# First-head prologue on raw features: six projections ahead of the token norm, in a one-core hybrid block

### What does this kernel compute?

```python
def rmsnorm(x, g):
    y = x * lax.rsqrt(jnp.mean(x * x, axis=-1, keepdims=True) + EPS)
    return y * g

h = rmsnorm(x, norm1_g)                       # x: (1, 512, 1024)
hg_q, hg_f, hg_i, hg_g, ... = split(h @ w_in) # 1024 columns each, 128 per head
log_f = log(lb + (1 - lb) * sigmoid(hg_f))
o_hg = hgrn2_scan(silu(hg_q), log_f, hg_i)    # 8 heads of 128
y_hg = rmsnorm(o_hg, hg_norm_g) * silu(hg_g)
```

### What does the change do?

The features also arrive already turned (`xt`), and the change takes the first projections from those, before any norm: `yh`/`yl` are the rounded part and remainder of feature times gain. All four slabs of head 0 and the F and Q slabs of head 1 are projected from them; the token factor, which belongs to a column of the output, is put on as the result leaves its bank (`raw_out`). The factors reach all partitions by a matmul of ones with four diagonal blocks (`rs_diag`, into b7, kept as `rs_all`). The turning on TensorE goes away. The normed `hh`/`hl`, which the other slabs read from the G slab of head 1 on, are made by VectorE and ScalarE (`normed`, `normed_hi`, `normed_lo`) between the scan preparations of head 0. The remainders of slabs 0 to 2 are made by VectorE; G and I have banks of their own. Fifteen matmuls on a zeroed tile run ahead of the first slab. The order of loads becomes: slab 0, features, slab 1, tokens, slabs 2 and 3, table. The removed lines are those of the kernel above.

```diff
+            def features_in(i):
+
+                at = slice((0, 2, 4)[i], (2, 4, 8)[i])
+                sp.dma_start(xT[:, at, :], xt[:, at, :]).then_inc(S[f"f_in{i}"], 16)
+
+            def tokens_in(i):
+
+                sp.dma_start(xs[:, 2 * i:2 * i + 2, :], x.rearrange("a (b p) d -> p (a b) d", p=P)[:, 2 * i:2 * i + 2, :]
+                             ).then_inc(S[f"x_in{i}"], 16)
+
+            load(0, 0, 0)
+            for i in range(3):
+                features_in(i)
+            load(1, 1, 0)
+            tokens_in(0)
+            tokens_in(1)
+            load(2, 2, 0)
+            load(3, 3, 0)
+            sp.dma_start(oneh[0:64, :], onehot_d[0:64, :]).then_inc(S["onehot_in"], 16)
...
+            pool.wait_ge(S["slab_hi"], 4)
+            slab_lo(3)
...
             def project(j0, it=None, k=0, src=(hh, hl), n=KT, base=0, t0=None, first=True, last=True,
-                        ready=(), order=(), lo=None, late=None):
+                        ready=(), order=(), lo=None, late=None, own=None):
 
                 t0 = j0 if t0 is None else t0
-                bank, s = acc[t0 % 2], j0 % 4
+                bank, s = acc[t0 % 2] if own is None else own, j0 % 4
                 pe.wait_ge(S["slab_split"], lin(2 * (j0 + 1), it, 2 * k) if lo is None else lo)
-                if first:
+                if first and own is None:
                     wait(pe, acc_free[t0 % 2], lin(t0 // 2, it, k // 2))
...
+            pe.wait_ge(S["zero_set"], 2)
+            for _ in range(WARM):
+                mm(blk(b5, 0), spare[:, :], spare[:, :], start=True, stop=True)
+
+            for f in range(KT):
+                project(J_HG + HG_F, src=(yh, yl), order=(f,), first=f == 0, last=f == KT - 1,
+                        ready=[(S["raw_hi"], f + 1)], late=(S["raw_lo"], f + 1), lo=1 if f < KT // 2 else 2)
+            for f in range(KT):
+                project(J_HG + HG_Q, src=(yh, yl), order=(f,), first=f == 0, last=f == KT - 1, lo=3 if f < KT // 2 else 4)
+            for f in range(KT):
+                project(J_HG + HG_G, src=(yh, yl), order=(f,), first=f == 0, last=f == KT - 1, lo=5 if f < KT // 2 else 6,
+                        own=b2)
+                if f == 1:
+                    pe.wait_ge(S["ident_in"], 16)
+                    for b in range(NB):
+                        pe.wait_ge(S["pro_d"], b + 1)
+                        ins = mm(blk(b7, b), ones, rs_diag[:, b, :], start=True, stop=True)
+                    ins.then_inc(S["pro_b"], 1)
+            project(J_HG + HG_I, src=(yh, yl), own=b3)
             pe.wait_ge(S["params_in"], 16)
             pe.wait_ge(S["onehot_in"], 16)
-                mm(acc[1][32 * c:32 * c + AT_HEADS, :], par[0:64, PAR["rel"]:PAR["rel"] + AT_HEADS],
+                mm(b6[32 * c:32 * c + AT_HEADS, :], par[0:64, PAR["rel"]:PAR["rel"] + AT_HEADS],
                    oneh[0:64, c * T:(c + 1) * T], start=True, stop=True).then_inc(S["wb_mm"], 1)
...
                 j0 = J_HG + 4 * (p if it is not None else u)
+                start = it is None and u == 0
+                src = (yh, yl) if start and part < HG_G else (hh, hl)
                 if part == 0:
-                    project(j, it, 8)
+                    project(j, it, 8, src=src)
                 else:
-                    project(j, it, 8, order=range(4), last=False)
+                    project(j, it, 8, src=src, order=range(4), last=False,
+                            ready=[(S["nrm_lo"], f + 1) for f in range(4)] if start and part == HG_G else ())
                     hg_half(2 * part, u, p, j0, it)
-                    project(j, it, 8, order=range(4, 8), first=False)
+                    project(j, it, 8, src=src, order=range(4, 8), first=False,
+                            ready=[(S["nrm_lo"], f + 5) for f in range(4)] if start and part == HG_G else ())
                 hg_half(2 * part + 1, u, p, j0, it)
...
+            def token_factors(b):
+
+                act.wait_ge(S[f"x_in{b // 2}"], 16)
+                A(xq[:, b, :], xs[:, b, :], ACT.Square, accum_out=x_ss[:, 0, b:b + 1]).then_inc(S["pro_rs"], 1)
+                if b == NB - 1:
+                    ss, rs = x_ss[:, 0, :], x_ss[:, 1, :]
+                    act.wait_ge(S["pro_rs"], NB)
+                    A(rs, ss, ACT.Ln, scale=1.0 / D, bias=EPS).then_inc(S["pro_rs"], 1)
+                    act.wait_ge(S["pro_rs"], NB + 1)
+                    A(rs, rs, ACT.Exp, scale=-0.5).then_inc(S["pro_rs"], 1)
+
+            def normed_hi(f):
+
+                act.wait_ge(S["nrm_t"], f + 1)
+                A(hh[:, f, :], (b4, b5)[f % 2][:, :], ACT.Copy).then_inc(S["nrm_hi"], 1)
...
+            def raw_in():
+
+                first_hi(0)
                 act.wait_ge(S["params_in"], 16)
                 for f in range(KT):
+                    act.wait_ge(S[f"f_in{min(f // 2, 2)}"], 16)
+                    A(yh[:, f, :], xT[:, f, :], ACT.Identity, scale=pc("norm1", f)).then_inc(S["raw_hi"], 1)
+                first_hi(1)
                 act.wait_ge(S["lb_step"], 1)
                 A(lbt[:, 1, :], lbt[:, 0, :], ACT.Exp).then_inc(S["lb_step"], 1)
+                token_factors(0)
+                token_factors(1)
+                token_factors(2)
+                first_hi(2)
+                token_factors(3)
+                act.dma_start(con[:, K_BD:N_CONST], const_d[:, K_BD:]).then_inc(S["masks_in"], 16)
+                act.wait_ge(S["pro_b"], 1)
+                A(rs_all[:, :], b7[:, :], ACT.Copy).then_inc(S["pro_rs"], 1)
+                first_hi(3)
...
+                    if start:
+                        for f in range(5, KT):
+                            normed_hi(f)
+                        slab_hi(J_HG + HG_I + 3)
...
             hg_sigmoid(0, unit[0], J_HG, None)
-            copy_turned(J_HG + HG_Q, unit[0][:, HG_Q, :])
+            for f in range(3):
+                normed_hi(f)
             slab_hi(J_HG + HG_Q + 3)
             hg_silus(0, unit[0], J_HG, None)
-            copy_out(J_HG + HG_G, unit[0][:, HG_G, :])
+            normed_hi(3)
+            normed_hi(4)
+            hg_gate(0, unit[0], J_HG, None)
             slab_hi(J_HG + HG_G + 3)
-            hg_gate(0, unit[0], J_HG, None)
...
+            def first_lo(j):
+
+                dve.wait_ge(S["slab_hi"], j + 1)
+                for half in range(2):
+                    w, h, r = (t[:, j, half * KT // 2:(half + 1) * KT // 2].rearrange("p k f -> p (k f)") for t in (wl, wh, raw))
+                    TT(w, r, h.bitcast(F32), ALU.subtract).then_inc(S["slab_split"], 1)
+
+            first_lo(0)
...
             for f in range(KT):
-                dve.wait_ge(S["nrm_hi"], f + 1)
-                STT(hl[:, f, :], psum[2 + f % 6][:, :], pc("norm1", f), hh[:, f, :].bitcast(F32),
...
+                dve.wait_ge(S["raw_hi"], f + 1)
+                STT(yl[:, f, :], xT[:, f, :], pc("norm1", f), yh[:, f, :].bitcast(F32),
+                    ALU.mult, ALU.subtract).then_inc(S["raw_lo"], 1)
+            first_lo(1)
...
+            dve.wait_ge(S["ident_in"], 16)
+            dve.tensor_copy(onr[:, :], ones).then_inc(S["ones_set"], 1)
+            first_lo(2)
+            dve.wait_ge(S["pro_rs"], NB + 2)
+            for b in range(NB):
+                TS(rs_diag[:, b, :], ident, x_ss[:, 1, b:b + 1], None, ALU.mult).then_inc(S["pro_d"], 1)
+            for i in range(2):
+                dve.tensor_copy(at2[i][:, :], zero[:, 0:1].broadcast_to([P, T])).then_inc(S["lb_step"], 1)
...
+            def raw_out(i, bank, done, u=0):
+
+                dve.wait_ge(S["slab_used"], J_HG + 4 * u + i + 1)
+                if i == HG_G:
+                    TT(unit[u][:, i, :], bank[:, :], rs_all[:, :], ALU.mult).then_inc(done, 1)
+                    return
+                (a, b), (p, q), (c, d) = even_odd(bank[:, :]), even_odd(rs_all[:, :]), slots(unit[u][:, i, :])
+                TT(c, a, p, ALU.mult)
+                TT(d, b, q, ALU.mult).then_inc(done, 1)
+
+            def raw_forget(u):
+
+                raw_out(HG_F, acc[0], S["lb_step"], u)
+                dve.wait_ge(S["lb_step"], 9 + u)
+                TS(unit[u][:, HG_F, :], unit[u][:, HG_F, :], -40.0, None, ALU.max).then_inc(acc_free[0], 1)
+
+            def normed(f):
+
+                wait(dve, S["nrm_lo"], f - 1)
+                STT((b4, b5)[f % 2][:, :], xT[:, f, :], pc("norm1", f), b7[:, :], ALU.mult, ALU.mult).then_inc(S["nrm_t"], 1)
+
+            def normed_lo(f):
+
+                dve.wait_ge(S["nrm_hi"], f + 1)
+                TT(hl[:, f, :], (b4, b5)[f % 2][:, :], hh[:, f, :].bitcast(F32), ALU.subtract).then_inc(S["nrm_lo"], 1)
+
+            dve.wait_ge(S["pro_rs"], NB + 3)
+            dve.wait_ge(S["lb_step"], 8)
+            raw_forget(0)
+            normed(0)
+            raw_out(HG_Q, acc[1], acc_free[1])
+            normed(1)
+            normed_lo(0)
+            normed(2)
+            normed_lo(1)
             hg_forget(0)
+            normed(3)
+            normed_lo(2)
+            normed(4)
```

(129 more changed lines are left out.)

### What did one profiled run look like?

How to read it: one execution, slowest core, us unless ns; L and a number is a source line. 1 busy time by engine, 2 the same in 40 slices (tenths; PEclk the granted TensorE clock), 3 DMA queues, 4 the chain that set the end, 5 groups by cost and what they waited for, 6 DMA issues and landing times.

```text
span 1516.8 us, 20833 instructions
## 1 busy us (share of the span) xinstructions
PE 1504.0 (99%) x7144; PEld 1232.3 (81%) x7144; DVE 811.6 (54%) x1387; ACT 737.2 (49%) x1177; POOL 663.7 (44%) x510
## 2 busy tenths in 40 slices
PE   7999999999999999999999999999999999999999
PEld 6888888888888888888888888888888887777777
DVE  4777778533247731677633445554552335756761
ACT  6667665424346432566653444444443344545551
POOL 5433433454544454433344444444455554334432
PEclk9999999999999999999999999999999999999999
DMA  5222222233322333232333333223333342222222
GB/s 191 84 70 70 83 70 70 94 93 120 125 76 77 101 122 97 83 111 98 106 112 97 95 94 96 96 97 96 97 101 107 111 140 90 84 94 94 84 58 96
DMA packets 40022, 147.19 MB, mean 97 GB/s; under 512 B 4400, under 2 KB 4912, under 8 KB 38928
## 3 DMA queue, kind: packets, MB, share of 16 engines
q1 hardware_dynamic: 37088, 132.79, 28.0%
q10 hardware_dynamic: 2864, 13.45, 2.3%
HBM read 144.05 MB, written 2.18 MB: 96 GB/s over the span
## 4 chain that ended last, share of the span: by engine, by line
PE 98%; DVE 1%; ACT 0%; DMA 0%; issue 0%; SPq 0%; DVEq 0%
PE bank L528 27%; PE bank L532 27%; PE bank L531 27%; PE bank L745 3%; PE bank L1017 3%; PE bank L632 1%; PE bank L763 1%; PE bank L936 1%; PE bank L926 1%; PE bank L917 1%; PE bank L685 0%; PE bank L1008 0%; PE bank L687 0%; PE bank L558 0%; PE bank L673 0%; DMA xs<-x 0%
## 5 line engine op out<-in xcount | busy, mean ns | idle before, releaser
L456 POOL TENSOR_TENSOR wl<-raw,wh 128x512 fp32r<-128x512 f32 x488 | 644.0, 1341 | 832.4 <-ACT wh L1060 820.7
L528 PE MATMUL bank<-hh,wh 128*128 128x512 f32 x832 | 331.2, 398 | 0.0
L532 PE MATMUL bank<-hh,wl 128*128 128x512 f32 x832 | 324.6, 390 | 0.0
L531 PE MATMUL bank<-hl,wh 128*128 128x512 f32 x832 | 324.2, 390 | 0.0
L528 PE MATMUL bank<-yh,wh 128*128 128x512 f32 x800 | 314.8, 393 | 0.6 <-DVE au L2363 0.4
L1060 ACT ACTIVATE wh<-raw 128x1024 fp32r<-128x1024 f32 x241 | 252.7, 1050 | 128.5 <-DMA raw<-slabs 128.4
L532 PE MATMUL bank<-yh,wl 128*128 128x512 f32 x800 | 311.6, 389 | 0.0
L531 PE MATMUL bank<-yl,wh 128*128 128x512 f32 x800 | 311.5, 389 | 0.0
L532 PEld LDWEIGHTS bank<-hh,wl 128*128 128x128 f32 x832 | 156.2, 188 | 33.6
L528 PEld LDWEIGHTS bank<-hh,wh 128*128 128x128 f32 x832 | 156.3, 188 | 32.7 <-issue 1.1
L531 PEld LDWEIGHTS bank<-hl,wh 128*128 128x128 f32 x832 | 156.4, 188 | 31.0
(11 more groups left out here) (359 smaller groups left out, 2026.8 us busy)
## 6 DMA issues: line engine op xcount, KB each, us to landing
raw<-slabs SPq DMA_DIRECT2D x245, 512.0 KB, 3.5
xT<-row_scratch ACTq DMA_DIRECT2D x6, 1024.0 KB, 4.9
xs<-x SPq DMA_DIRECT2D x4, 512.0 KB, 5.7
xT<-xt ACTq DMA_DIRECT2D x2, 1024.0 KB, 5.0
wb<-bias_scratch ACTq DMA_DIRECT2D x1, 1792.0 KB, 8.5
wb<-bias_scratch ACTq DMA_DIRECT2D x2, 896.0 KB, 4.4
out<-a_l SPq DMA_DIRECT2D x4, 256.0 KB, 4.9
out<-au SPq DMA_DIRECT2D x3, 256.0 KB, 2.0
```

The costliest lines, as they stand in the source:

```text
L456: pool.tensor_tensor(slab(wl, i, half), slab(raw, i, half), slab(wh, i, half).bitcast(F32), ALU.subtract).then_inc(S["slab_split"], 1)
L528: mm(bank[:, :], wh[:, s, b, :], xh, start=first and i == 0, stop=False)
L531: mm(bank[:, :], wh[:, s, b, :], xl, start=False, stop=False)
L532: ins = mm(bank[:, :], wl[:, s, b, :], xh, start=False, stop=last and i == len(order) - 1)
```

### How long did it take before?

| what | value |
| --- | --- |
| median of 3 runs | 1518.44 us (1517.93 to 1518.89) |
| profiled execution, its own time | 1518.59 us |
| its span in the trace | 1516.8 us |
| TensorE matmul busy | 1504.0 us (99%) |
| VectorE busy | 811.6 us (54%) |
| ScalarE busy | 737.2 us (49%) |
| GpSimd busy | 663.7 us (44%) |
| chain that ended last, by engine | PE 98%, DVE 1% |

### What happened to the run time?

New time over old: 1.0032, so close to no change.

The changed kernel takes 1523.55 us (median of 6 runs, 1523.27 to 1523.85) against 1518.5 us before: ratio 1.0032, 95% interval 1.0022 to 1.0042, so 5 us slower. The profiled execution took 1523.36 us at a span of 1521.6 us, 4.8 us above the span before.

A forecast was written before the change was run, and what follows sets the result against it. TensorE was taken to bound the kernel; factors near 22 us plus VectorE's passes gave 42.8 us, plus 4 us for ScalarE 47 us for step 2, against 46.93. Hence 1518.2 us, 8 times in 10 between 1513.8 and 1521.8.

The forecast's parts named there:

- The first products: Start of the kernel, slab 0: the first product comes near 7.5 us instead of 15.46.
- The series: VectorE's passes from the factors to step 2's operand, alternating with ScalarE: 42.8 us before waits, 47 us with them.
- what it saved at the start: TensorE ahead of step 2: without any new wait, step 2 would start near 39.6 us, 7.3 us earlier.
- my sum: VectorE from factors near 22 us: passes of 3.4, 10.9, 2, 3.5 and 0.95 us, plus 4 us for ScalarE.
- the term of the factors: Ahead of VectorE's passes: factors need both token loads, fourth square and the bank's copy, and stand near 22 us.
- the last remainder: VectorE's final pass before step 2 of head 0: priced at 0.95 us.
- all behind it as unchanged: After step 2 of head 0: step 2 at 47 us against 46.93, later stages unchanged.

### Why was the prediction wrong?

**The cause of the 5 us.** 2.2 us are TensorE's clock, and 2.7 to 2.9 us the lateness of what VectorE and ScalarE hand to head 0's scan and to the slabs around it. With nothing but zero products (matmuls of zeros that fill TensorE's waits ahead of slabs 4 and 5) the changed kernel took 1521.35 us, 2.2 us less, and its clock never fell. What it still stood above the kernel before was 2.7 us: slab 5, the Q slab of head 1, waits for a VectorE pass and started 2.75 us later than before. With that pass moved forward and zeros ahead of step 2 the time was the same within 0.1 us (1521.42 us, 2.9 us above), and it was the operands of the scan's step 2 and level 2 that came late. With less work on VectorE and ScalarE it took 1518.30 us against 1518.62 of the kernel before, run beside it. That kernel scales slab I, the last of head 0, out early, fills the wait ahead of slab 4 with zeros, makes three of the eight normed tiles on 16 of 512 columns only (so it leaves out a part of the result), and has the rounding and the table's copies out of the way on ScalarE. So the lateness as a whole is shown to lie on these two engines; the share of each piece of work is not. The first products were not at fault: the first came at 7.84 us, forecast 7.5, and slab 4 started at 35.54 us, 2.7 us earlier than before (38.27), with a wait of 1.83 us already behind it.

**The series was the right mechanism, and nearly the right size.** I forecast that TensorE would wait away what it saved at the start, since step 2 of head 0's scan, in the middle of slab 5, hangs on the scaled-out slabs, the normed tiles and the scan preparations, all in series on VectorE and ScalarE. That is what happened. I put step 2's operand at 47 us and it was ready at 48.28. From the token factors to that operand it took 25.0 us, just as in my sum (VectorE busy for 21.4 and waiting for 3.6, forecast 20.8 and 4); the match is partly luck, since single terms were off. The 1.3 us are the term of the factors, which stood at 23.28 us instead of 22: ScalarE had them at 20.41 us, VectorE's diagonal blocks took until 21.32, the matmuls started at 21.59, and ScalarE's copy of the bank ended at 23.28. One term that was off is the last remainder: it took 1.41 us where I had priced 0.95. GpSimd made a slab's remainder beside it, and in a run where GpSimd started later it took 0.96. The Trainium skill, page GPSIMD Engine Reference, section 1 (Specifications), says that GpSimd shares its memory interfaces with VectorE and contends with VectorE instructions of two SBUF inputs; the trace agrees, 1.41 against 0.96 us.

**The sum ended at the wrong operand.** I followed the series to step 2 and took all behind it as unchanged. The copy for the next scan step, level 2, waits on ScalarE behind two slab copies and the table. With slab 5 let go early and the clock held, TensorE waited 0.69 us for that copy, level 2 came 2.8 us later than before, and the time was 1521.42 us, 2.9 us above the kernel before; the lateness of step 2's operand alone, 48.28 against a step that started at 46.93 us, would have given 1.3.

**A release that was not counted.** I let slab 5 run its first half while VectorE worked. It could not start: the bank's semaphore counts releases, the scaling out of slab I gives one although that slab has a bank of its own, and that pass stood last, ending at 46.54 us. The bank itself had been free since 25.9 us, when slab Q was scaled out. So TensorE was idle for 5.01 us in one piece. The 1.83 us wait ahead of slab 4 has the same form: it ended with the scaling out of slab G (until 35.39 us), which has its own bank too, while slab 4's bank had been free since 24.5 us; no run moved that pass. Moving the pass of slab I alone brought nothing clear of noise (1523.11 us), because the wait only moved to the operands behind it; the release fixed where TensorE waited and not how long.

**The wait was priced as its length.** This is the step that put the time outside the range. I took a wait of TensorE as lost time and nothing more. In the 5.01 us the granted clock fell from 1.00 to 0.50, from 2.4 to 1.2 GHz, and the twelve products behind it took 5.07 us instead of 2.85. The Trainium skill, page TensorE: Matmul & The Clock Gate, Part 1, says that the slow clock is the default state and that activity lifts it; the trace agrees, with 0.50 in the idle stretch and 1.00 again behind the products. With the clock kept the time, 1521.35 us, is inside my range and still 2.7 us on the slow side.

### What carries over to other kernels?

When work leaves the engine that bounds a kernel and lands on engines that prepare its next operands, follow every operand of the stage to its end in each engine's program order, not only the first, and count which pass gives each semaphore increment that a wait needs. A wait on TensorE costs more than its length once the clock falls in it; look at the granted clock of the idle stretch and of the products behind it, and price both. Filling the wait with products of zeros is a cheap test that parts the two costs: here 5 us became 2.2 and 2.7.

### What did the runs show of the hardware?

A short wait sometimes drops the clock and sometimes not: behind the same wait of 1.8 us ahead of slab 4 the clock stood at 1.00 in the profiled execution of the changed kernel and at 0.50 in that of the run with slab I scaled out early; in the run with zero products ahead of slab 5 alone the times spread over 2.76 us, and with this wait filled too, eleven runs stayed within 0.76 us.

At the start the matmuls run at half rate though the column of the granted clock reads 1.00. The fifteen first matmuls of the changed kernel (128x128, float32) took 6.52 us, 0.43 us each. In the run with both waits filled, 24 of the same shape ahead of slab 5 took 5.27 us until slab 5 began, 0.22 us each. The transposes of the kernel before show the like: the 24 first took 5.36 us, 0.22 us each, and four of the later ones 0.36 us, 0.09 us each; that is a factor of 2.4, so the clock's factor of two would not be all of it. So the durations say more there than the column.
